# Gate projection as eight split columns of a value projection, mean square from token rows, and loads in parts

### Which function is being tuned?

```python
h = rms_norm(x, norm_pre_mix[l])                  # x * rsqrt(mean(x^2) + eps) * gain
proj = h @ w_in                                   # 1024 channels to S5, mLSTM, RWKV and MoBA columns
u_s5, p_ml, p_rw, p_mb = split_cols(proj, (GW, ML_COLS, RW_COLS, MB_COLS))
...
q, k, v, o, i_pre, f_pre = split_cols(p, (GW, GW, GW, GW, nh, nh))    # mLSTM, nh = 4 heads
log_i = gate(i_pre, i_bias)
bcum = jnp.cumsum(jax.nn.log_sigmoid(gate(f_pre, f_bias)), axis=-1)
```

### Which lines change?

Three things. The gates' eight weight columns are rounded to a high part (ScalarE) and a rest (VectorE) and stand beside the 256 columns of `ml_v`, so that they come out token by token with the values; two transposes bring them into rows. The mean square of x is taken per token by ScalarE's running sum over x's token rows (`xres`, formerly loaded at the wkv slots), and its inverse root is spread over partitions by a product of ones with a diagonal. Constants, parameters and memory are loaded in other parts and at other slots.

```diff
-GATES = 36
+GATES = 2 * NH
+GATE_ROWS = 36
...
@@ CONST: "ident" and "time" now stand before "onehot", in the first part; PARAM: "w2a2", "g2", "w_gate" before the rest
-PARAM_FIRST = PARAM["w_gate"][0]
+PARAM_FIRST, PARAM_MORE = PARAM["w2a2"][0], PARAM["w_glu"][0]
...
+            def values_and_gates(n, names, banks, act):
+
+                for name, b in zip(names, banks):
+                    pe_open(pe, name, b)
+                pe.wait_ge(S["gate_split"], 4)
+                for j in range(2):
+                    i = 2 * n + j
+                    wait_rest(pe, i)
+                    for m in range(2):
+                        o = bank[banks[m]][:, 0:256 + GATES]
+                        for k in range(4):
+                            kt = 4 * j + k
+                            last = mm3(o, [x[:, kt, m * P:(m + 1) * P] for x in act],
+                                       [x[:, k, :] for x in w_gated[j]], kt == 0, kt == KD - 1)
+                        if j == 1 and m == 0:
+                            last.then_inc(full[banks[0]], 1)
+                    used(last, i, names[1] if j else None)
...
@@ TensorE, inside rw_k
-            o = pe_open(pe, "x_sumsq", 2)
-            pe.wait_ge(S["ones_in"], 16)
-            pe.wait_ge(S["x_summed"], 3)
-            mm(o[:, 0:T], const("ones"), sq_x[:, 0, :])
+            o = pe_open(pe, "rstd_x", 2)
+            pe.wait_ge(S["x_diag"], 2)
             for m in range(2):
-                last = mm(o[:, T + m:T + m + 1], sq_x[:, 0, m * P:(m + 1) * P], const("ones")[:, 0:1])
+                last = mm(o[:, m * P:(m + 1) * P], const("ones"), x_diag[:, m, :])
...
@@ TensorE, after ml_k
-            o = pe_open(pe, "gates", 2)
-            pe.wait_ge(S["gate_gain"], 1)
-            for k in range(KD):
-                last = mm(o[0:GATES, 0:T], v3(prm("w_gate"), GATES)[:, k, :], hT[:, k, :], k == 0, k == KD - 1)
-            last.then_inc(full[2], 1)
...
-            split_values(7, "ml_v", 0, h_split)
-            split_channel_major(8, "ml_o", 1, h_split)
+            values_and_gates(7, ("ml_v0", "ml_v1"), (0, 2), h_split)
+            split_channel_major(8, "ml_o", 1, h_split, None, (0,))
+            o = pe_open(pe, "gates", 7)
+            moved(pe, "ml_v0")
+            moved(pe, "ml_v1")
+            for m in range(2):
+                last = nc.tensor.transpose(o[0:GATE_ROWS, m * P:(m + 1) * P], gate_cols[:, m, 0:GATE_ROWS], const("ident"))
+            last.then_inc(full[7], 1)
+            split_channel_major(8, "ml_o", 1, h_split, None, (1,))
...
@@ SyncE, ahead of slot n
                 if n == 2:
                     sp.dma_start(cst[:, 0:CONST_FIRST], consts_d[:, 0:CONST_FIRST]).then_inc(S["ones_in"], 16)
-                if n == 3:
+                    for m in range(2):
+                        sp.dma_start(xres[:, m, :], x_rows[m * P:(m + 1) * P, :]).then_inc(S[f"xres{m}_in"], 16)
+                if n == 4:
+                    sp.dma_start(par[:, PARAM_FIRST:PARAM_MORE], params_d[:, PARAM_FIRST:PARAM_MORE]).then_inc(S["params_in"], 16)
+                if n == 5:
                     sp.dma_start(cst[:, CONST_MORE:], consts_d[:, CONST_MORE:]).then_inc(S["consts_in"], 16)
-                if n == 4:
-                    sp.dma_start(par[:, PARAM_FIRST:], params_d[:, PARAM_FIRST:]).then_inc(S["params_in"], 16)
-                if n == 5:
+                if n == 6:
                     sp.dma_start(mem_h, v3(mem_t, NMEM)).then_inc(S["mem_in"], 16)
+                    sp.dma_start(par[:, PARAM_MORE:], params_d[:, PARAM_MORE:]).then_inc(S["more_params_in"], 16)
                 if n == S_WKV:
                     sp.dma_start(gain_, gain_rows(0)).then_inc(S["gain_in"], 16)
-                    sp.dma_start(xres, x_rows.rearrange("(m p) c -> p m c", p=P)).then_inc(S["xres_in"], 16)
...
@@ ScalarE
+            def gated_values(m, name):
+
+                o = wait_full(act, name)
+                act.wait_ge(S["rstd_col"], 1)
+                act.wait_ge(S["zeros_ready"], 2)
+                a.activation(v3(gate_cols[:, m, :], 32)[:, :, 0:NH], v3(o[:, 256:256 + GATES], NH), ACT.Copy,
+                             scale=rstd_col[:, m:m + 1])
+                a.activation(mlv[:, m, :], o[:, 0:256], ACT.Copy, scale=rstd_col[:, m:m + 1]).then_inc(free_of(name), 1)
...
-            def x_square(j):
-                ks = slice(4 * j, 4 * j + 4)
-                a.activation(sq_x[:, ks, :], hT[:, ks, :], ACT.Square).then_inc(S["sq_ready"], 1)
+            def x_square(m):
+                a.activation(flat(sq_x[:, 4 * m:4 * m + 4, :]), xres[:, m, :], ACT.Square,
+                             accum_out=ssq[:, m:m + 1]).then_inc(S["sq_ready"], 1)
...
-            highs(2)
-            x_square(0)
             highs(4)
-            x_square(1)
+            for m in range(2):
+                act.wait_ge(S[f"xres{m}_in"], 16)
+                x_square(m)
+            act.wait_ge(S["ones_in"], 16)
+            act.wait_ge(S["sq_ready"], 2)
+            a.activation(rstd_col, ssq[:, 0:2], ACT.Ln, bias=const("eps6"), scale=1.0 / D).then_inc(S["sq_ready"], 1)
             a.activation(step, prm("log_step"), ACT.Exp).then_inc(S["s5_step"], 1)
+            act.wait_ge(S["sq_ready"], 3)
+            a.activation(rstd_col, rstd_col, ACT.Exp, scale=-0.5).then_inc(S["rstd_col"], 1)
+            act.wait_ge(S["rstd_col"], 1)
+            for m in range(2):
+                a.activation(x_diag[:, m, :], const("ident"), ACT.Copy, scale=rstd_col[:, m:m + 1]).then_inc(S["x_diag"], 1)
             o = wait_full(act, "rel")
             a.activation(E[0:NH, 0, :], o[0:NH, 0:384], ACT.Copy).then_inc(free_of("rel"), 1)
             highs(6)
-            act.wait_ge(S["ones_in"], 16)
-            o = wait_full(act, "x_sumsq")
-            a.activation(rstd_col, o[:, T:T + 2], ACT.Ln, bias=const("eps6"), scale=1.0 / D)
-            inv_root("x_sumsq", rstd_x, T, 1.0 / D, "eps6").then_inc(S["rstd_x"], 1)
-            a.activation(rstd_col, rstd_col, ACT.Exp, scale=-0.5).then_inc(S["rstd_col"], 1)
-            act.wait_ge(S["rstd_col"], 1)
+            o = wait_full(act, "rstd_x")
+            a.activation(rstd_x, o[:, 0:T], ACT.Copy).then_inc(free_of("rstd_x"), 1)
...
             highs(12)
+            act.wait_ge(S["params_in"], 16)
+            for j in range(2):
+                a.activation(w_gated[j][0][:, :, 256:256 + GATES], raw_gates(j), ACT.Copy).then_inc(S["gate_split"], 1)
...
@@ VectorE
-            dve.wait_ge(S["sq_ready"], 2)
-            sum_tiles(dve, v, sq_x, "x_summed")
...
             x_scale("rw_r")
+            rests(9)
             dve.wait_ge(S["theta"], 5)
             v.scalar_tensor_tensor(sin, cos, ROUND, sin, ALU.subtract, ALU.subtract).then_inc(S["theta"], 1)
-            rests(9)
...
-            dve.wait_ge(S["params_in"], 16)
-            w_gate = v3(prm("w_gate"), GATES)
-            v.tensor_tensor(w_gate, w_gate, spread(prm("pre_mix"), GATES), ALU.mult).then_inc(S["gate_gain"], 1)
...
             rests(13)
+            for j in range(2):
+                dve.wait_ge(S["gate_split"], j + 1)
+                high, rest_ = (x[:, :, 256:256 + GATES] for x in w_gated[j])
+                v.tensor_tensor(rest_, raw_gates(j), high.bitcast(F32), ALU.subtract).then_inc(S["gate_split"], 1)
...
-            x_scale("gates", GATES, 1)
```

More of the change, by code:

```diff
@@ L45 @@
 CONST, NCONST = columns([
-    ("ones", P), ("eps6", 1), ("eps12", 1), ("eps_gn", 1), ("eps6_xd", 1), ("round", 1), ("half_pi", 1), ("onehot", 384), ("ident", P), ("pair_ones", P), ("strict", P), ("incl", P), ("causal_add", 384),
-    ("levels", LEVELS * HD), ("level0_t", HD), ("ident64", HD), ("time", T), ("head_sel", NH * P), ("pair_sel", 2 * P),
+    ("ones", P), ("eps6", 1), ("eps12", 1), ("eps_gn", 1), ("eps6_xd", 1), ("round", 1), ("half_pi", 1), ("ident", P), ("time", T), ("onehot", 384), ("pair_ones", P), ("strict", P), ("incl", P), ("causal_add", 384),
+    ("levels", LEVELS * HD), ("level0_t", HD), ("ident64", HD), ("head_sel", NH * P), ("pair_sel", 2 * P),
 ])
@@ L54 @@
     ("pre_ffn", 8), ("norm_mem", 8), ("lam_re", 8), ("lam_im", 8), ("log_step", 8), ("i_bias", 1),
-    ("f_bias", 1), ("rel", 4), ("w_gate", KD * GATES), ("w2a2", GW), ("g2", GW), ("w_glu", 2 * GW),
+    ("f_bias", 1), ("rel", 4), ("w2a2", GW), ("g2", GW), ("w_gate", KD * GATES), ("w_glu", 2 * GW),
     ("b_re", GW), ("b_im", GW), ("c_re", GW), ("c_im", GW),
 ])
-PARAM_FIRST = PARAM["w_gate"][0]
+PARAM_FIRST, PARAM_MORE = PARAM["w2a2"][0], PARAM["w_glu"][0]
 W_IN_ORDER = ["rw_wag", "rw_k", "rw_r", "rw_v", "s5_u", "ml_q", "ml_k", "ml_v", "ml_o", "mb_q", "mb_k", "mb_v"]
@@ L168, in trunk_kernel @@
         blocks = [slice(0, HD), slice(HD, P)]
-        (Vt_, BKt_, R_, U_, S0_), at = carve(at, [512, 512, 256, 512, 256])
+        (BKt_, Vt_, R_, U_, S0_), at = carve(at, [512, 512, 256, 512, 256])
         Vt, BKt, U, S0 = v3(Vt_, 256), v3(BKt_, 256), v3(U_, 256), v4(S0_, 2, HD)
```

(61 more changed lines are left out.)

### Where does the old version spend its time?

How to read it: one execution, slowest core, us unless ns; L and a number is a source line. 1 busy time by engine, 2 the same in 40 slices (tenths; PEclk the granted TensorE clock), 3 DMA queues, 4 the chain that set the end, 5 groups by cost and what they waited for, 6 DMA issues and landing times.

```text
span 483.0 us, 8227 instructions
## 1 busy us (share of the span) xinstructions
PE 473.8 (98%) x3330; PEld 410.5 (85%) x3330; DVE 345.0 (71%) x488; ACT 270.5 (56%) x442; POOL 107.1 (22%) x73
## 2 busy tenths in 40 slices
PE   9999999999999999999999999999999999999995
PEld 6999798989888877889998888888888888888884
DVE  3999999999779887888455836767676777742234
ACT  5778884416332337688557656655555555454342
POOL 0005427792575600000000000000000000344450
PEclk9999999989999999999999999999999999999999
DMA  7875329221310226264633542465555545455502
GB/s 271 325 320 175 153 88 347 79 99 45 130 58 35 89 88 261 85 212 147 242 142 132 183 167 88 164 228 176 187 208 210 179 175 182 172 192 216 197 0 87
DMA packets 12697, 78.91 MB, mean 163 GB/s; under 512 B 1487, under 2 KB 2164, under 8 KB 4084
## 3 DMA queue, kind: packets, MB, share of 16 engines
q1 hardware_dynamic: 12660, 78.39, 45.4%
HBM read 77.33 MB, written 1.84 MB: 164 GB/s over the span
## 4 chain that ended last, share of the span: by engine, by line
PE 69%; DVE 5%; issue 1%; ACT 1%; POOL 0%; DVEq 0%
PE bank L414 68%; ACT arena L1437 1%; DVE arena L2010 1%; DVE arena L1877 1%; DVE arena L2079 0%; DVE arena L1876 0%; DVE wm_rest L385 0%; PE bank L977 0%; PE bank L946 0%; DVE h L1941 0%; DVE arena L2030 0%; PE bank L652 0%; POOL arena L1153 0%; DVE kx L1950 0%; DVE arena L2008 0%
## 5 line engine op out<-in xcount | busy, mean ns | idle before, releaser
L414 PE MATMUL bank<-h,w_high 128*128 128x512 f32 (+1 forms) x392 | 120.4, 372 | 0.0
L379 ACT ACTIVATE w_high<-ring 128x1024 fp32r<-128x1024 f32 x63 | 66.2, 1058 | 60.4 <-PE bank L414 60.4
L385 DVE TENSOR_TENSOR w_rest<-ring,w_high 128x1024 fp32r<-128x1024 f32 x51 | 63.2, 1245 | 49.3 <-ACT w_high L379 49.2
L414 PE MATMUL bank<-h,w_rest 128*128 128x256 f32 x320 | 89.6, 280 | 0.0
L414 PEld LDWEIGHTS bank<-h,w_high 128*128 128x128 f32 x392 | 68.7, 188 | 13.6 <-issue 0.4
L385 POOL TENSOR_TENSOR w_rest<-ring,w_high 128x1024 fp32r<-128x1024 f32 x7 | 16.8, 2401 | 260.2 <-ACT w_high L379 260.2
L414 PEld LDWEIGHTS bank<-h,w_rest 128*128 128x128 f32 x320 | 60.5, 189 | 0.0
L414 PE MATMUL bank<-arena 64*64 64x64 f32 (+8 forms) x794 | 52.2, 254 | 1.6 <-POOL arena L1119 1.1
L414 PEld LDWEIGHTS bank<-arena 64*64 64x64 f32 (+4 forms) x794 | 42.6, 144 | 11.7 <-issue 4.1
L385 DVE TENSOR_TENSOR w_rest<-third_slot,w_high 128x1024 fp32r<-128x1024 f32 x27 | 32.7, 1222 | 27.3 <-ACT w_high L379 27.2
L414 PE MATMUL bank<-h,we_high 128*128 128x256 f32 x256 | 47.2, 286 | 1.0 <-DVE we_rest L385 0.5
(11 more groups left out here) (339 smaller groups left out, 1022.0 us busy)
## 6 DMA issues: line engine op xcount, KB each, us to landing
ring<-weights SPq DMA_DIRECT2D x49, 1024.0 KB, 4.8
third_slot<-weights SPq DMA_DIRECT2D x15, 1024.0 KB, 4.8
gain<-gains SPq DMA_DIRECT2D x3, 512.0 KB, 5.7
cst<-consts SPq DMA_DIRECT2D x1, 1216.0 KB, 8.5
par<-params SPq DMA_DIRECT2D x1, 1168.0 KB, 10.8
kx<-x_t SPq DMA_DIRECT2D x2, 512.0 KB, 6.0
ring<-weights SPq DMA_DIRECT2D x2, 512.0 KB, 6.8
vx<-mem_t SPq DMA_DIRECT2D x1, 1024.0 KB, 10.2
```

Of the source, the lines that this page charges most:

```text
L379: nc.scalar.activation(split_half(i)[0], raw_half(i), ACT.Copy).then_inc(S["w_high"], 1)
L385: e.tensor_tensor(rest_, raw_half(i), high.bitcast(F32), ALU.subtract).then_inc(rest_done(i)[0], 1)
L414: return nc.tensor.matmul(out_, lhsT, rhs, start=start, stop=stop, skip_group_check=True)
```

### How long did it take before?

| | before |
|---|---|
| median of 3 runs | 484.91 us (484.78 to 485.35) |
| profiled execution, its own time | 484.75 us |
| span of the trace | 483.0 us |
| TensorE products busy | 473.8 us (98%), 3330 |
| TensorE weight loads busy | 410.5 us (85%) |
| VectorE busy | 345.0 us (71%), 488 instructions |
| ScalarE busy | 270.5 us (56%), 442 instructions |
| GpSimd busy | 107.1 us (22%), 73 instructions |
| mean of transfers | 163 GB/s |

### Faster or slower?

The kernel now needs 0.69% more time.

The change made the kernel slower: 488.66 us (median of 10 runs, 487.94 to 490.33) against 485.47 us before (10 runs), ratio 1.0069, 95% interval 1.0057 to 1.0080.

The account below looks back on a forecast made before the run. TensorE and VectorE were taken to share the limit, so the lesser net saving, TensorE's 2.9 us against VectorE's 3.5 us, counts, with moved loads neutral: 484.9 - 2.9 = 482.0 us, range 480.5 to 483.8.

Parts of the forecast that it names:

- Net on TensorE: 2.9 us: Gate products gone, 3.64 us, less 0.2 us wider value products and 0.5 us transposes; should pass through to the end.
- A busy share of 4.00 in 4 us: TensorE runs almost without a gap, a 256-column product every 0.11 us (4.00/36), so it shares the limit.
- Net on VectorE 3.5 us: Over the first 110 us: 2.40, 0.99 and 0.42 us leave, about 0.3 us returns; ScalarE waits at 38 us may swallow some.
- the 0.99 us for the gate weights: VectorE's gain on the gate weights, claimed to leave its list: 0.99 us.
- The moved loads I count as neutral: x's rows fill a transfer hole at 12 to 16 us, constants leave weight slot 3, memory comes later: no net effect.
- The strongest way to the other side: Late memory, constants or ScalarE copies stall both engines, TensorE stays longer at half clock: about 486.5 us; slower, chance 0.06.
- the 1.6 us of the clock: TensorE, left idle, stays longer at the half clock seen at 107 us: 1.6 us for 3.2 us of it.
- the stall of 3 us beyond the saving: Late memory, constants or ScalarE copies ahead of the new transposes stall TensorE and VectorE some 3 us more than saved.

### Why was the prediction wrong?

Forecast were 482.0 us with a range up to 483.8 us and 0.86 for faster; it took 488.66 us against 485.47 us, ratio 1.0069 (1.0057 to 1.0080).

**Main cause.** The loss is the sum of two things, about half each, and neither is the arithmetic that was exchanged.

First, the parameter buffer became 224 columns (896 bytes a partition) narrower, all buffers behind it moved, and TensorE's last stretch, the feed-forward block, whose code is the same, went from 165.28 to 167.29 us. With 224 unused columns put behind the parameters, and nothing else different, it took 165.28 us again and the kernel 487.09 instead of 488.66 us. These two were timed in different rounds; by their ratios to the kernel before, 1.0047 and 1.0069, the difference is 1.1 us. In one and the same rounds, taking the columns away from a kernel that otherwise stood level with the one before cost 1.7 us (485.24 to 486.96 us).

Second, new orders of loads and of ScalarE's work kept VectorE waiting in the first 42 us: its waits rose from 2.2 to 7.5 us while its work fell by 2.40 us, and TensorE's stretch that starts near 115 us came 2.2 us later. With the mean square, the load of memory and the reduction of the angles put back to their old places, and the 224 unused columns, the kernel took 485.24 us against 485.15 us for the one before.

**"Net on TensorE: 2.9 us", which should pass through to the end.** This was the step that failed first. The arithmetic was removed as forecast: the gate products of 3.64 us are gone. But TensorE was ahead of VectorE there, and the gate products filled its waiting time. In a kernel that had only the gate projection changed, TensorE waited 1.33 us and 1.91 us for VectorE where it had waited 0.46 us, and in the 4 us behind the second wait its granted clock was 0.57, with 23 products where a stretch at full clock has 36. That kernel took 484.73 us, ratio 0.9994 (0.9986 to 1.0003). A busy share of 4.00 in 4 us had been read as a limit; it says that TensorE had work, not that the rest of the kernel waited for it. What VectorE had gained in that kernel, 0.57 us at 71 us, went where it then waited for TensorE at its lower clock. In the change with the mean square, the memory load and the angles put back, a lead of 0.66 us at 89 us was gone behind a longer stretch of half clock near 105 us. Two traces show this; no run isolates the clock.

**"Net on VectorE 3.5 us."** The pieces left as forecast: 2.40 us of tree sum, 0.99 us of gate weights, 0.42 us of scaling; 0.28 us came in. But the tree sum's 2.40 us stood where VectorE would otherwise wait for ScalarE. The step that was missed is whose list the work moves to: two squares of 1.06 us, their two sums, the root and two diagonals (0.69 us together) came to stand on ScalarE in a row ahead of its work for the weights of slot 2, and VectorE's rests of that slot started at 20.90 us instead of 19.81 us. Putting the old mean square back, with its 2.40 us on VectorE, cost nothing (486.72 against 487.09 us).

Also the 0.99 us for the gate weights were over-sized: about half came back, since the two small operations behind it now took 1.09 instead of 0.60 us, in the kernel with only the gate projection changed as in the change. GpSimd's sums of memory's squares ran until 38.46 + 6.31 = 44.77 us in the kernel before, beside the multiplication of the gate weights at 44.09 us, and beside the first of those two operations without it; so part of the 0.99 us may have been not the work but its neighbour.

**"The moved loads I count as neutral."** Wrong in two places. The hole of the transfers at 12 to 16 us is filled, but slot 2 queues behind x's rows, and when it landed differed: ScalarE did not wait for it in the trace of the change, and waited 0.24 and 1.36 us in two others with the same transfers up to there (the change with the unused columns, and that with memory moved back). And memory, moved from ahead of slot 5 to ahead of slot 6, was issued at 31.22 instead of 22.61 us, since the list that issues transfers first waits until the rests of weight slot 3 are made. ScalarE waited 0.85 us for it at 38 us, and VectorE stood behind ScalarE. With memory and the large constants changed about, the kernel took 486.08 against 487.09 us. That memory comes later was even said in the prediction; whether it lies on the path was not asked, though ScalarE's square of it stood at 36.47 us in the old timeline and its landing could be read there at 22.6 + 10.2 = 32.8 us, 3.7 us ahead of its use.

**The strongest way to the other side** named two of these things, late memory and TensorE's half clock after idle time, with 486.5 us. The direction and part of the mechanism were there, and the chance of 0.06 was far too low. Its sum is also short: 486.5 is 484.9 us and the 1.6 us of the clock, and the stall of 3 us beyond the saving that it speaks of is not in it; with both it would be 489.5 us. Half of what happened, the placement, was not named at all.

**What stays open.** Which property of the addresses makes the wide products slower was not tried; only two placements were. The later reduction of the angles was undone only together with the other two, so its own share (487.09 - 485.24 = 1.85 us, less 1.0 us for memory and about 0.4 us for the mean square, some 0.45 us) is worked out and not measured. The 0.4 us for the mean square is within the intervals; the rows say 0.65 us for its execution. Differences of this size can also be the clock's: the traces of the change with the unused columns and of the one with memory moved back have a stretch of half clock near 149 us (granted clock 0.50 and 0.51 from 148 to 150 us) that the change and the kernel with the old mean square do not have (1.00).

### What carries over to other kernels?

Where several in-order engines feed one another, take the waits of the engine that is served as the measure of who is ahead: work taken from an engine that is ahead turns into idle time, and on TensorE the clock can fall behind that idle time (3.64 us of products removed here gave 0.3 us, which is not clear of nothing). When work moves from a full engine to one with gaps, ask what now stands behind it in the receiving engine's list, and for each load that is moved compare its landing with the first use in the old timeline, counting what the issuing engine itself must wait for. And change a buffer's size only with an eye on everything behind it: hold the placement with unused columns before comparing two kernels, or a change of 0.3% or so may be the addresses alone.

### What did the runs show of the hardware?

- The speed of TensorE's wide float32 products depended on where the buffers lie. A pair of a 512-column and a 256-column product took (342.82 - 339.70)/9 = 0.347 us at one placement and (344.91 - 341.73)/9 = 0.353 us with everything 896 bytes lower. The mean over 320 to 400 us was 0.347 us in all six traces of the first placement and 0.353 us in both of the second; 320 such pairs make 2.1 us. The last rows of those two counts are:

```profile
342.82 0.39 PE L414 MATMUL bank<-h,w_high 128*128 128x512 f32 x1
```

```profile
344.91 0.40 PE L422 MATMUL bank<-h,w_high 128*128 128x512 f32 x1
```

The products of the last stage, with other operands, kept 389 ns in both. The Trainium skill, "TensorE: Matmul & The Clock Gate", Part 1, gives columns/2.4 GHz plus about 2.5 ns as the distance from one product to the next, an estimate of 0.325 us for such a pair; the rows here are 0.022 and 0.028 us above it, and measurement decides.
- Behind a wait for VectorE near 62 us the change's TensorE ran at a granted clock of 0.50 from 64 to 66 us, and with only the gate projection changed it was 0.57 over the 4 us behind a wait of 1.91 us. In the change with the mean square, the memory load and the angles put back, the same two waits (1.34 and 1.87 us) were followed by a clock of 1.00 from 68 to 72 us, so the same idle time does not always cost the clock; there it was 0.50 from 105 to 109 us instead.
- VectorE's operations took longer beside GpSimd's sums of memory's squares. Two rests of weight halves took 4.08 us there, in the kernel before:

```profile
40.09 4.08 DVE L385 TENSOR_TENSOR we_rest<-ring,we_high 128x1024 fp32r<-128x1024 f32 x2
```

At 19.81 us, with GpSimd idle, two such rests took 2.36 us. Two small operations (128x256, by a scalar per partition) took 1.09 us instead of 0.60 us when the first of them fell beside the sums; that one took 0.83 us and the second, behind them, 0.34 us. The Trainium skill, "SBUF — State Buffer", "SBUF: two separate sides", says that VectorE, in some of its modes or with two inputs in SBUF, and GpSimd contend for a shared pair of ports that one of them holds for a whole instruction; the longer times agree with such a contention, but no run here isolated it.
